# Two attention loops of an encoder layer: the order of turning, scores and maxima, the place of the side work, and the products of v

## The chip, the cores and the metric

The kernel runs on one core of a Trainium2 chip. The metric is the time of one execution on the device in microseconds (us); the median of three runs of the kernel before is 2577.03 us (2576.94 to 2579.33).

A core has four engines that matter here, each with its own queue, and they wait for each other by counters (semaphores): TensorE (PE in the profile) multiplies matrices and turns tiles, VectorE (DVE) and ScalarE (ACT) work on rows and read PSUM, where TensorE writes, GpSimd (POOL) works on rows in SBUF. SyncE (SP) issues most of the transfers.

## The reference

One step of an encoder layer: a feed-forward block, attention of two kinds side by side, and a second feed-forward block, on 1024 prompt rows and 8 streams of 16 new rows. This change touches the attention of the prompt rows only. Each kind has 8 heads; for each head, with `q`, `k`, `v` of 1024 rows (64 columns in v and in fox's q and k, 96 in mla's q and k):

```
s = einsum('bqhd,bkhd->bhqk', q, k) * scale
if decay: s = s + (lq[t] - lk[s])          # "fox", the forgetting attention
s = where(mask, s, -inf)                   # mla: by chunks of 64; fox: s <= t
p = softmax(s)
o = einsum('bhqk,bkhd->bqhd', p, v)
```

Everything is computed in float32. The kernel gets that precision by splitting a number into a high part (a form that TensorE takes in one pass) and a low part, the rest, and adding up products of the parts.

## The kernel before, in words

`mla_prompt` (the latent attention) and `fox_prompt` (the forgetting one) stand in the layer one after the other, with the attention of the sample streams between them. Both run the same loop over 64 row steps: 8 heads n, and in each head 8 row tiles t of 128 rows; `g` counts both. Row tile t sees t + 1 tiles of keys, so a row has 128 to 1024 columns. A row passes through these stations:

- `score(g)` on TensorE: q times k into one of two PSUM places, three products for mla, two for fox, and a small one that adds the mask. It waits until the exponential two rows earlier has read the place.
- `maximum(g)` on VectorE (L1696 and L2015): the negated maximum of the row.
- `exponent(g)` on ScalarE (L1635 and L1955): exp of the row into SBUF, with its sum; a short read-out of the sum follows.
- `flip_row(g)` on TensorE (L1576 and L1901): the weights are turned in groups of up to four tiles, rows 0 to 3 in one group and rows 4 to 7 in two, into one of two PSUM banks. A bank is free when `weights_low` has taken the group before the last.
- `weights_high(g)` on ScalarE (L1644 and L1964) and `weights_low(g)` on VectorE (L1702 and L2021): the high part of a turned group, and the rest.
- `values(n, h, pieces)` on TensorE: weights times v, for the early rows (h = 0, row tiles 0 to 3) and the late ones (h = 1). v's high and low parts stand side by side as 128 weight columns (`vv`), so two passes (weights high, weights low) give both halves of the output in 128 partitions; `take_low` on ScalarE copies the lower 64 partitions out and `copy_out` on VectorE adds the upper ones to them.

The order on each queue is written out by hand. Each engine runs the loop over g from -LEAD, where LEAD is 2: TensorE does score(g+2), then flip_row(g); VectorE does maximum(g+2), then weights_low(g); ScalarE does weights_high(g), then exponent(g+2). Behind these, in certain row steps, stand the pieces of side work:

- The next head's q and k (four pieces, `PREP_STEP`): TensorE turns them (`prep`), ScalarE copies the high part (`high`, L1623 and L1947), VectorE takes the low one (`low`, L1686 and L2010); in fox GpSimd copies the high part once more (`double`).
- v's high part (`v_high` on ScalarE, in `V_STEP`) and low part (`v_low` on GpSimd).
- values: late pieces of the head before in `PV_LATE`, early pieces in `PV_EARLY`.
- The outputs (`LATE_OUT_STEP`, `EARLY_OUT_STEP`): take_low (L1650 and L1970) and copy_out (L1714 and L2033), then `normalise` on GpSimd, which multiplies by the inverse of the sums; `invert` on VectorE makes it, and SyncE spreads it by two transfers.

In fox's last head ScalarE also issues eight loads of the output projection's weights, behind step 0 (`load_next`). The lines of the step constants:

```
PREP_STEP = {1: 0, 2: 1, 3: 2, 4: 3}
PV_LATE = {0: (0, 1), 1: (2, 3), 2: (4, 5), 3: (6, 7)}
PV_EARLY = {6: (0, 1), 7: (2, 3)}
V_STEP, LATE_OUT_STEP, EARLY_OUT_STEP, INVERT_STEP = 3, 4, 0, 6
```

Of the kernel before, what the change touches and what calls it, by code (L numbers as in the profile page):

```python
# [1438 lines left out]
PREP = 4  # L1439
PREP_STEP = {1: 0, 2: 1, 3: 2, 4: 3}  # L1440
PV_LATE = {0: (0, 1), 1: (2, 3), 2: (4, 5), 3: (6, 7)}
PV_EARLY = {6: (0, 1), 7: (2, 3)}
V_STEP, LATE_OUT_STEP, EARLY_OUT_STEP, INVERT_STEP = 3, 4, 0, 6
NP_ROWS = 3
# [14 lines left out]
def mla_prompt(nc, ident, ident_bf, mask_bf, q_rows, kv_rows, krope, acc, early_hi, early_lo, inverse_out, load_next, limit):  # L1459
# [8 lines left out]
    with Tools(nc, "mla") as k:  # L1468
# [43 lines left out]
        with k.block() as block:  # L1512
# [17 lines left out]
            def _(pe):  # L1530
# [73 lines left out]
                for g in range(-LEAD, ROWS):  # L1604
                    n, t = divmod(g, PT)
                    if g + LEAD < ROWS:
                        score(g + LEAD)
                    if g >= 0:
                        flip_row(g)
                        if n + 1 < H and t in PREP_STEP:  # L1610
                            prep(n + 1, PREP_STEP[t])
                        if n and t in PV_LATE:
                            values(n - 1, 1, PV_LATE[t])
                        if t in PV_EARLY:
                            values(n, 0, PV_EARLY[t])
# [3 lines left out]
            def _(act):  # L1619
# [43 lines left out]
                for g in range(-LEAD, ROWS):  # L1663
                    n, t = divmod(g, PT)
                    if g >= 0:
                        weights_high(g)
                    if g + LEAD < ROWS:
                        exponent(g + LEAD)
                    if g >= 0:
                        if n + 1 < H and t in PREP_STEP:  # L1670
                            high(n + 1, PREP_STEP[t])
                        if t == V_STEP:
                            v_high(n)
                        if n and t == EARLY_OUT_STEP:
                            take_low(n - 1, 0)
                        if n and t == LATE_OUT_STEP:
                            take_low(n - 1, 1)
                for h in range(HALVES):
                    take_low(H - 1, h)

            @block.vector
            def _(dve):
# [39 lines left out]
                for g in range(-LEAD, ROWS):  # L1722
                    n, t = divmod(g, PT)
                    if g + LEAD < ROWS:
                        maximum(g + LEAD)
                    if g >= 0:
                        weights_low(g)
                        if n + 1 < H and t in PREP_STEP:
                            low(n + 1, PREP_STEP[t])
                        if n and t == EARLY_OUT_STEP:  # L1730
                            copy_out(n - 1, 0)
                        if n and t == LATE_OUT_STEP:
                            copy_out(n - 1, 1)
                        if t == INVERT_STEP:
                            invert(n)
                for h in range(HALVES):
                    copy_out(H - 1, h)

# [35 lines left out]
def fox_prompt(nc, ident, ident_bf, mask_bf, decay, rows, loaded, acc, v_parts, decayT, inverse_out, load_next):  # L1774
# [11 lines left out]
    with Tools(nc, "fox") as k:  # L1786
# [3 lines left out]
        late_hi, late_lo = [k.sb(f"late_{n}", [P, PT, HALF], F32R) for n in ("hi", "lo")]  # L1790
        vv, low_rows, o_raw, scale_rows = v_parts
        nmax, total = [k.sb(n, [P, ROWS]) for n in ("nmax", "total")]
# [5 lines left out]
        pT_hi, pT_lo = (early_hi[:, :, :], late_hi[:, :, :]), (early_lo[:, :, :], late_lo[:, :, :])  # L1798
        out_of = (turn, out)
        turned, hi_ok, lo_ok, doubled = k.sem("turned"), k.sem("hi_ok"), k.sem("lo_ok"), k.sem("doubled")  # L1800
# [4 lines left out]
        flipped, pt_hi, pt_lo = k.sem("flipped"), k.sem("pt_hi"), k.sem("pt_lo")  # L1805
        v_hi_ok, v_lo_ok, pv_ok, low_out, o_taken = k.sem("v_hi_ok"), k.sem("v_lo_ok"), k.sem("pv_ok"), k.sem("low_out"), k.sem("o_taken")

# [22 lines left out]
        with k.block() as block:  # L1830
# [29 lines left out]
            def _(pe):  # L1860
# [43 lines left out]
                def values(n, h, pieces):  # L1904
                    b = n % 2
                    for c in pieces:
                        if c == 0:
                            pe.wait_ge(pt_lo, groups_through(PT * n + HT * h + HT - 1))
                            pe.wait_ge(v_lo_ok, n + 1)
                            if h:  # L1910
                                if n:
                                    pe.wait_ge(o_copied, 2 * n)
                            elif n + 1 < H:
                                pe.wait_ge(lo_ok, PREP * (n + 2))
                        c0 = max(0, c - HT * h) * P
                        dst = out_of[h][:, c0:HALF]
                        high, low = pT_hi[h][:, c, c0:HALF], pT_lo[h][:, c, c0:HALF]
                        pe.matmul(dst, vv[b][:, c, :], high, start=(c == 0), stop=False)
                        last = pe.matmul(dst, vv[b][:, c, :], low, start=False, stop=(c == HT * (h + 1) - 1))
                        if c == HT * (h + 1) - 1:  # L1920
                            last.then_inc(pv_ok, 1)
# [6 lines left out]
                for g in range(-LEAD, ROWS):  # L1928
                    n, t = divmod(g, PT)
                    if g + LEAD < ROWS:  # L1930
                        score(g + LEAD)
                    if g >= 0:
                        flip_row(g)
                        if n + 1 < H and t in PREP_STEP:
# [8 lines left out]
            def _(act):  # L1943
# [21 lines left out]

                def take_low(n, h):
                    act.wait_ge(pv_ok, 2 * n + h + 1)
                    if n or h:
                        act.wait_ge(o_copied, 2 * n + h)
                    act.activation(low_rows, out_of[h][VD:P, :], ACT.Copy).then_inc(low_out, 1)  # L1970

                def v_high(n):
                    if n >= 2:
                        act.wait_ge(pv_ok, 2 * (n - 1))
                    if n == 0:
                        act.wait_ge(loaded[1], 16)
                    act.activation(vv[n % 2][:, :, 0:VD], v_rows(n), ACT.Copy).then_inc(v_hi_ok, 1)

# [5 lines left out]
                for g in range(-LEAD, ROWS):  # L1984
# [5 lines left out]
                    if g >= 0:  # L1990
                        if n + 1 < H and t in PREP_STEP:
                            high(n + 1, PREP_STEP[t])
                        if t == V_STEP:
                            v_high(n)
                        if n and t == EARLY_OUT_STEP:
                            take_low(n - 1, 0)
                        if n and t == LATE_OUT_STEP:
                            take_low(n - 1, 1)
                        if n == H - 1 and t == 0:
                            act.wait_ge(turned, PREP * H)  # L2000
                            load_next(act)
                for h in range(HALVES):
                    take_low(H - 1, h)

            @block.vector
            def _(dve):
# [22 lines left out]
                def copy_out(n, h):  # L2029
                    dve.wait_ge(low_out, 2 * n + h + 1)  # L2030
                    if n:
                        dve.wait_ge(o_taken, 2 * n + h - 1)
                    dve.tensor_tensor(o_raw[:, h, :], out_of[h][0:VD, :], low_rows, ALU.add).then_inc(o_copied, 1)  # L2033

# [5 lines left out]
                for g in range(-LEAD, ROWS):  # L2040
                    n, t = divmod(g, PT)
                    if g + LEAD < ROWS:
                        maximum(g + LEAD)
                    if g >= 0:
                        weights_low(g)
                        if n + 1 < H and t in PREP_STEP:
                            low(n + 1, PREP_STEP[t])
                        if n and t == EARLY_OUT_STEP:
                            copy_out(n - 1, 0)
                        if n and t == LATE_OUT_STEP:  # L2050
                            copy_out(n - 1, 1)
                        if t == INVERT_STEP:
                            invert(n)
                for h in range(HALVES):
                    copy_out(H - 1, h)

            @block.gpsimd
            def _(pool):
# [13 lines left out]
                def v_low(n):  # L2072
                    pool.wait_ge(v_hi_ok, n + 1)
                    pool.tensor_tensor(vv[n % 2][:, :, VD:2 * VD], v_rows(n), plain(vv[n % 2][:, :, 0:VD]), ALU.subtract).then_inc(v_lo_ok, 1)

# [670 lines left out]
def layer(nc, x_prompt, x_sample, cache_ckv, cache_krope, cache_fk, cache_fv, cache_logf, g1_pre, g1_post, w1_gu, w1_down,  # L2746
# [14 lines left out]
    with Tools(nc, "all") as k:  # L2761
# [55 lines left out]
        with Tools(nc, "mix") as m:  # L2817
# [46 lines left out]
            with Tools(nc, "dec_all") as d:  # L2864
# [7 lines left out]
                sample_attention(nc, ident, ident_bf, mask_bf[:, 2 * P:2 * P + NEW], pair_pick[:, :], own, cache_ckv, cache_krope, cache_fk, cache_fv, fox_rows, ckv_out, acc, fox_prompt_rows, fox_loaded, keys_in, tri[:, :], ones[:, :], logf, decay)  # L2872
                fox_v = Region(nc, "fox_v", xT_at + 2 * PT * FW * 4, 4 * PT * VD * 4 + HALF * 4)
                fox_o = Region(nc, "fox_o", xT_at + 63488, 2 * SEQ * 4)
                v_parts = [[fox_v.take(f"vv{b}", [P, PT, 2 * VD], F32R) for b in range(2)], fox_v.take("low_rows", [VD, HALF])[:, :], fox_o.take("raw", [VD, HALVES, HALF]), fox_o.take("scale_rows", [VD, SEQ])]
                decayT = nc.alloc_sbuf_tensor_at("decayT", [4 * H, SEQ], F32R, offset=places_end + PT * FW * 4)
# [55 lines left out]
```

## Time and profile before

| | |
|---|---|
| median of three runs | 2577.03 us |
| the profiled execution | 2577.59 us, its span 2575.8 us |
| PE busy | 2349.7 us, 91% |
| DVE busy | 1547.3 us, 60% |
| ACT busy | 997.5 us, 39% |
| POOL busy | 820.9 us, 32% |

All numbers of the profile come from one execution. "Busy" is the time in which at least one instruction of an engine runs; matmuls overlap and their ends are modelled, so a busy PE isn't PE at its peak. The mla loop runs from about 1107 to 1298 us of the span, the fox loop from about 1448 to 1648 us. A span of 40 slices has 64 us in each.

### The profile page before, as it was taken

The numbers are of one execution on the slowest core, as the hardware profiler recorded it, in microseconds if no ns is written. First come the engines' busy times: TensorE is split into PE (matmuls) and PEld (weight loads), VectorE is DVE, ScalarE is ACT, GpSimd is POOL, SyncE is SP. The second block draws the span as 40 slices with busy tenths as digits, with TensorE's granted clock in tenths as the row PEclk, the third lists the DMA queues.
The fourth block names the chain that finished last, engine by engine and source line by source line (L and its number), as shares of the span: only waits on it lengthen the run. The fifth ranks groups of instructions, "written<-read, shape, count | busy, mean of one in ns | idle before, by whom it ended". The sixth has DMA issues, their size and how long they took to land. (4 is left out here: it accounts for less than half of the span.)

```text
span 2575.8 us, 41219 instructions
## 1 busy us (share of the span) xinstructions
PE 2349.7 (91%) x14523; PEld 2108.0 (82%) x14523; DVE 1547.3 (60%) x2502; ACT 997.5 (39%) x2013; POOL 820.9 (32%) x647
## 2 busy tenths in 40 slices
PE   5999999999989999878889878796999999999985
PEld 4999999998867789767766666685999999998864
DVE  7766666655587223366643566666766666655565
ACT  6222222233454112466633366534322222233443
POOL 1544444434461000012221032223444444434452
PEclk8999999999999999899989888897999999999998
DMA  4444444367564221010054200223344444456663
GB/s 151 126 151 131 150 141 158 125 202 239 185 220 165 104 72 39 24 38 9 13 214 160 84 10 14 107 98 98 101 158 141 141 145 135 144 190 211 199 208 134
DMA packets 247809, 330.90 MB, mean 128 GB/s; under 512 B 34416, under 2 KB 141040, under 8 KB 245648
## 3 DMA queue, kind: packets, MB, share of 16 engines
q1 hardware_dynamic: 246544, 325.26, 38.4%
q10 hardware_dynamic: 1152, 4.19, 0.4%
q8 instruction: 63, 1.03, 0.2%
q14 instruction: 50, 0.41, 0.0%
HBM read 234.51 MB, written 94.75 MB: 128 GB/s over the span
## 5 line engine op out<-in xcount | busy, mean ns | idle before, releaser
L62 PE MATMUL ffn_bank<-x_hi,ffn_w_w_hi 128*128 128x256 f32 (+1 forms) x2464 | 736.0, 299 | 24.4 <-DVE x_lo L969 23.8
L63 PE MATMUL ffn_bank<-x_lo,ffn_w_w_hi 128*128 128x256 f32 (+1 forms) x2464 | 734.1, 298 | 0.0
L64 PE MATMUL ffn_bank<-x_hi,ffn_w_w_lo 128*128 128x256 f32 (+1 forms) x2464 | 734.0, 298 | 0.0
L62 PEld LDWEIGHTS ffn_bank<-x_hi,ffn_w_w_hi 128*128 128x128 f32 x2464 | 472.4, 192 | 27.0 <-DVE x_lo L969 26.2
L63 PEld LDWEIGHTS ffn_bank<-x_lo,ffn_w_w_hi 128*128 128x128 f32 x2464 | 472.7, 192 | 0.0
L64 PEld LDWEIGHTS ffn_bank<-x_hi,ffn_w_w_lo 128*128 128x128 f32 x2464 | 472.3, 192 | 0.0
L738 POOL TENSOR_TENSOR ffn_split_dn_lo<-ffn_in_dn_raw,ffn_split_dn_hi 128x512 fp32r<-128x512 f32 x176 | 250.7, 1429 | 289.1 <-ACT ffn_split_dn_hi L805 283.5
L724 POOL TENSOR_TENSOR ffn_w_w_lo<-gu_raw,ffn_w_w_hi 128x512 fp32r<-128x512 f32 x176 | 239.6, 1362 | 300.3 <-ACT ffn_w_w_hi L755 300.1
L1001 DVE TENSOR_TENSOR ffn_split_a_lo<-ffn_in_a_raw,ffn_split_a_hi 128x512 fp32r<-128x512 f32 (+2 forms) x176 | 218.5, 1257 | 176.2 <-ACT ffn_split_a_hi L807 176.1
L62 PE MATMUL ffn_bank<-ffn_split_dn_hi,ffn_split_a_hi 128*128 128x512 f32 x704 | 278.7, 396 | 22.8 <-DVE ffn_split_a_lo L1001 18.7
L724 POOL TENSOR_TENSOR ffn_w_w_lo<-ffn_w_s,ffn_w_w_hi 128x512 fp32r<-128x512 f32 x132 | 192.8, 1462 | 299.6 <-ACT ffn_w_w_hi L755 299.6
L63 PE MATMUL ffn_bank<-ffn_split_dn_lo,ffn_split_a_hi 128*128 128x512 f32 x704 | 276.5, 393 | 0.0
L64 PE MATMUL ffn_bank<-ffn_split_dn_hi,ffn_split_a_lo 128*128 128x512 f32 x704 | 276.3, 392 | 0.0
L755 ACT ACTIVATE ffn_w_w_hi<-ffn_w_s 128x512 fp32r<-128x512 f32 x132 | 83.4, 632 | 377.6 <-DVE ffn_w_s L915 298.4
L805 ACT ACTIVATE ffn_split_dn_hi<-ffn_in_dn_raw 128x512 fp32r<-128x512 f32 x176 | 110.9, 630 | 275.5 <-PE ffn_bank L64 223.5
L755 ACT ACTIVATE ffn_w_w_hi<-gu_raw 128x512 fp32r<-128x512 f32 x176 | 110.1, 627 | 276.2 <-PE ffn_bank L64 273.8
L62 PEld LDWEIGHTS ffn_bank<-ffn_split_dn_hi,ffn_split_a_hi 128*128 128x128 f32 x704 | 133.5, 190 | 58.8 <-POOL ffn_split_dn_lo L738 23.4
L960 DVE TENSOR_TENSOR ffn_w_a_st<-ffn_w_u,ffn_w_gate 128x320 f32<-128x320 f32 (+1 forms) x176 | 167.6, 991 | 0.1
L64 PEld LDWEIGHTS ffn_bank<-ffn_split_dn_hi,ffn_split_a_lo 128*128 128x128 f32 x704 | 133.7, 190 | 27.9
L63 PEld LDWEIGHTS ffn_bank<-ffn_split_dn_lo,ffn_split_a_hi 128*128 128x128 f32 x704 | 133.6, 190 | 27.1
L62 PE MATMUL ffn_bank<-in_hi,all_xT_hi 128*128 128x512 f32 (+2 forms) x360 | 131.3, 365 | 6.6 <-DVE all_xT_lo L181 6.6
L63 PE MATMUL ffn_bank<-in_lo,all_xT_hi 128*128 128x512 f32 (+2 forms) x360 | 130.7, 363 | 0.0
(420 smaller groups left out, 4031.0 us busy)
## 6 DMA issues: line engine op xcount, KB each, us to landing
gu_raw<-in_w_ffn_gu SPq DMA_DIRECT2D x88, 512.0 KB, 5.2
ffn_w_w_raw<-in_w_ffn_down SPq DMA_DIRECT2D x22, 1024.0 KB, 4.9
a_rows<-ffn_w_a_st SPq DMA_DIRECT2D x44, 512.0 KB, 2.8
t_rows<-ffn_w_w_raw SPq DMA_DIRECT2D x88, 256.0 KB, 2.3
s_rows<-ffn_w_a_st SPq DMA_DIRECT2D x88, 256.0 KB, 2.4
ffn_in_dn_raw<-in_w_ffn_down SPq DMA_DIRECT2D x88, 256.0 KB, 3.5
ffn_in_dn_raw<-t_rows SPq DMA_DIRECT2D x88, 256.0 KB, 2.8
ffn_in_a_raw<-s_rows SPq DMA_DIRECT2D x88, 256.0 KB, 3.0
```

What stands on the lines that cost most here:

```text
L62: pe.matmul(out, w_hi, x_hi, start=first, stop=False)
L63: pe.matmul(out, w_hi, x_lo, start=False, stop=False)
L64: return pe.matmul(out, w_lo, x_hi, start=False, stop=last)
L724: pool.tensor_tensor(w_lo[n][:, :, :], raw, plain(w_hi[n][:, :, :]), ALU.subtract).then_inc(w_lo_ok, 1)
L738: pool.tensor_tensor(dn_lo[e][:, :], dn_raw[r][:, :], plain(dn_hi[e][:, :]), ALU.subtract).then_inc(dn_lo_ok, 1)
L755: act.activation(w_hi[n][:, :, :], raw, ACT.Copy).then_inc(w_hi_ok, 1)
L805: act.activation(dn_hi[e][:, :], dn_raw[r][:, :], ACT.Copy).then_inc(dn_hi_ok, 1)
L960: dve.tensor_tensor(a_st[at.b][:, col:col + CW[c]], up[c][:, :], gate[c][:, :], ALU.mult).then_inc(prod_ok, 1)
L1001: dve.tensor_tensor(a_lo[e][:, c0:c1], a_raw[r][:, c0:c1], plain(a_hi[e][:, c0:c1]), ALU.subtract).then_inc(a_lo_ok, 1)
```

## The change

It changes the order within a row step on two engines, for both loops: TensorE does flip_row(g) before score(g+2), and VectorE does weights_low(g) before maximum(g+2). ScalarE's order stays. The side work moves to other row steps. In fox v's high and low parts become two tensors of 64 columns, values makes three passes (v high by weights high, v high by weights low, v low by weights high) into 64 partitions, take_low goes, and copy_out is a copy.

```diff
-PREP_STEP = {1: 0, 2: 1, 3: 2, 4: 3}
+PREP_STEP = {0: 0, 1: 1, 2: 2, 3: 3}
 PV_LATE = {0: (0, 1), 1: (2, 3), 2: (4, 5), 3: (6, 7)}
-PV_EARLY = {6: (0, 1), 7: (2, 3)}
-V_STEP, LATE_OUT_STEP, EARLY_OUT_STEP, INVERT_STEP = 3, 4, 0, 6
+PV_EARLY = {5: (0,), 6: (1, 2, 3)}
+V_STEP, LATE_OUT_STEP, EARLY_OUT_STEP, INVERT_STEP = 0, 6, 7, 7
...
 # TensorE, in mla_prompt and in fox_prompt
                     n, t = divmod(g, PT)
+                    if g >= 0:
+                        flip_row(g)
                     if g + LEAD < ROWS:
                         score(g + LEAD)
                     if g >= 0:
-                        flip_row(g)
                         if n + 1 < H and t in PREP_STEP:
...
 # VectorE, in mla_prompt and in fox_prompt
                     n, t = divmod(g, PT)
+                    if g >= 0:
+                        weights_low(g)
                     if g + LEAD < ROWS:
                         maximum(g + LEAD)
                     if g >= 0:
-                        weights_low(g)
                         if n + 1 < H and t in PREP_STEP:
                             low(n + 1, PREP_STEP[t])
-                        if n and t == EARLY_OUT_STEP:
-                            copy_out(n - 1, 0)
                         if n and t == LATE_OUT_STEP:
                             copy_out(n - 1, 1)
+                        if t == EARLY_OUT_STEP:
+                            copy_out(n, 0)
                         if t == INVERT_STEP:
                             invert(n)
-                for h in range(HALVES):
-                    copy_out(H - 1, h)
+                copy_out(H - 1, 1)
...
 # ScalarE, mla_prompt
-                        if n and t == EARLY_OUT_STEP:
-                            take_low(n - 1, 0)
                         if n and t == LATE_OUT_STEP:
                             take_low(n - 1, 1)
-                for h in range(HALVES):
-                    take_low(H - 1, h)
+                        if t == EARLY_OUT_STEP:
+                            take_low(n, 0)
+                take_low(H - 1, 1)
...
 # fox_prompt: values, copy_out; take_low and its calls are taken out
-                        pe.matmul(dst, vv[b][:, c, :], high, start=(c == 0), stop=False)
-                        last = pe.matmul(dst, vv[b][:, c, :], low, start=False, stop=(c == HT * (h + 1) - 1))
+                        pe.matmul(dst, v_hi[b][:, c, :], high, start=(c == 0), stop=False)
+                        pe.matmul(dst, v_hi[b][:, c, :], low, start=False, stop=False)
+                        last = pe.matmul(dst, v_lo[b][:, c, :], high, start=False, stop=(c == HT * (h + 1) - 1))
...
                 def copy_out(n, h):
-                    dve.wait_ge(low_out, 2 * n + h + 1)
+                    dve.wait_ge(pv_ok, 2 * n + h + 1)
                     if n:
                         dve.wait_ge(o_taken, 2 * n + h - 1)
-                    dve.tensor_tensor(o_raw[:, h, :], out_of[h][0:VD, :], low_rows, ALU.add).then_inc(o_copied, 1)
+                    dve.tensor_copy(o_raw[:, h, :], out_of[h]).then_inc(o_copied, 1)
...
```

## Rows read from the trace of the kernel before

**Rows 1.** The page, part 2: TensorE's granted clock in 40 slices.
```profile
PEclk8999999999999999899989888897999999999998
```

**Rows 2.** Windows: stretch, its us, busy us of each engine (instructions), clock, DMA.
```profile
core 0: us, PE busy (x) PEld busy (x) DVE busy (x) ACT busy (x) POOL busy (x), PEclk, DMA share, GB/s
1112.68:1130.78 18.10, 13.68 (x86) 11.13 (x87) 12.10 (x21) 13.13 (x31) 2.10 (x2) 0.95 0.10 36
1130.78:1268.36 137.58, 117.19 (x724) 98.32 (x723) 93.29 (x163) 93.41 (x212) 26.45 (x18) 0.94 0.04 13
1268.36:1285.08 16.72, 14.55 (x91) 11.85 (x89) 11.75 (x21) 11.38 (x29) 3.96 (x3) 1.00 0.07 17
1285.08:1291.57 6.49, 4.68 (x23) 4.27 (x23) 3.45 (x8) 3.97 (x7) 0.48 (x1) 0.74 0.05 13
1456.43:1475.21 18.78, 14.39 (x76) 11.51 (x76) 12.47 (x21) 13.01 (x31) 3.69 (x5) 0.78 0.01 1
1475.21:1617.47 142.26, 111.98 (x650) 92.40 (x649) 93.50 (x163) 93.41 (x211) 40.41 (x42) 0.87 0.04 13
1617.47:1635.49 18.02, 14.33 (x82) 11.55 (x80) 11.72 (x21) 11.15 (x28) 3.93 (x3) 0.91 0.64 248
1635.49:1641.63 6.14, 4.64 (x23) 3.92 (x23) 3.55 (x7) 3.95 (x7) 0.48 (x1) 0.72 0.02 3
1542.06:1548.88 6.82, 5.37 (x23) 5.11 (x24) 3.60 (x9) 3.24 (x7) 3.36 (x3) 0.50 0.01 1
```

**Rows 3.** Waits in fox's stretch: who waited for whom, us, times, longest.
```profile
PE fox_flip L1901 <- DVE fox_late_lo L2021: 25.1, 18, 3.0
```

**Rows 4.** Timeline of ScalarE in mla: start us, us, engine, line, what, [idle before].
```profile
1209.51 0.80 ACT L1635 ACTIVATE mla_p<-mla_scores,mla_nmax 128x640 f32<-128x640 f32 x1
...
1210.29 0.58 ACT L1623 ACTIVATE mla_kT_hi<-mla_turn 64x512 fp32r<-64x512 f32 x1
...
1212.49 0.90 ACT L1635 ACTIVATE mla_p<-mla_scores,mla_nmax 128x768 f32<-128x768 f32 x1
```

**Rows 5.** Timeline of VectorE, the same stretch.
```profile
1210.90 0.68 DVE L1686 SCALAR_TENSOR_TENSOR mla_kT_lo<-mla_turn,mla_kT_hi 64x512 fp32r<-64x512 f32 x1 [0.84 <-ACT mla_kT_hi L1623]
1211.51 0.94 DVE L1696 TENSOR_REDUCE mla_nmax<-mla_scores 128x1 f32<-128x768 f32 x1
```

**Rows 6.** Timeline of ScalarE in fox's last head, behind its issue of loads.
```profile
1626.65 0.38 ACT L1964 ACTIVATE fox_early_hi<-fox_flip 128x256 fp32r<-128x256 f32 x1 [2.74 <-PE fox_flip L1901]
1626.93 0.68 ACT L1955 ACTIVATE fox_p<-fox_scores,fox_nmax 128x512 f32<-128x512 f32 x1
1627.50 0.20 ACT L1955 ACTIVATION_READ_ACCUMULATOR fox_p<-fox_scores,fox_nmax 128x1 f32 x1
1627.59 0.49 ACT L1964 ACTIVATE fox_early_hi<-fox_flip 128x384 fp32r<-128x384 f32 x1
1628.25 0.80 ACT L1955 ACTIVATE fox_p<-fox_scores,fox_nmax 128x640 f32<-128x640 f32 x1 [0.17 <-DVE fox_nmax L2015]
```

**Rows 7.** Timeline of VectorE, the same stretch.
```profile
1627.06 0.42 DVE L2021 TENSOR_TENSOR fox_early_lo<-fox_flip,fox_early_hi 128x256 fp32r<-128x256 f32 x1 [1.85 <-ACT fox_early_hi L1964]
1627.40 0.81 DVE L2015 TENSOR_REDUCE fox_nmax<-fox_scores 128x1 f32<-128x640 f32 x1
```

**Rows 8.** Groups on VectorE in fox's stretch: busy us, mean ns, idle before.
```profile
L2015 DVE TENSOR_REDUCE fox_nmax<-fox_scores 128x1 f32<-128x128 f32 (+3 forms) x64 | 47.9, 749 | 8.0 <-PE fox_scores L1893 7.5
L2021 DVE TENSOR_TENSOR fox_late_lo<-fox_flip,fox_late_hi 128x512 fp32r<-128x512 f32 x64 | 35.3, 583 | 19.6 <-ACT fox_late_hi L1964 19.1
L2021 DVE TENSOR_TENSOR fox_early_lo<-fox_flip,fox_early_hi 128x128 fp32r<-128x128 f32 (+3 forms) x32 | 15.3, 479 | 2.3 <-ACT fox_early_hi L1964 2.2
```

**Rows 9.** Groups on ScalarE, fox's stretch, and the last in mla's.
```profile
L1955 ACT ACTIVATE fox_p<-fox_scores,fox_nmax 128x128 f32<-128x128 f32 (+3 forms) x64 | 47.4, 741 | 27.9 <-DVE fox_nmax L2015 27.8
L1977 ACT ACTIVATE fox_v_vv<-fox_x_rows 128x512 fp32r<-128x512 f32 x8 | 5.0, 619 | 0.0
...
L1650 ACT ACTIVATE all_acc<-mla_turn 64x512 f32<-64x512 f32 x8 | 4.8, 595 | 0.2
```

**Rows 10.** Timeline of TensorE in fox: two passes of values that follow each other.
```profile
1553.91 0.40 PE L1918 MATMUL fox_out<-fox_late_hi,fox_v_vv 128*128 128x512 f32 x1
1554.15 0.40 PE L1919 MATMUL fox_out<-fox_late_lo,fox_v_vv 128*128 128x512 f32 x1
```

More of the change, by code:

```diff
@@ L1790, in fox_prompt @@
         late_hi, late_lo = [k.sb(f"late_{n}", [P, PT, HALF], F32R) for n in ("hi", "lo")]
-        vv, low_rows, o_raw, scale_rows = v_parts
+        v_hi, v_lo, o_raw, scale_rows = v_parts
         nmax, total = [k.sb(n, [P, ROWS]) for n in ("nmax", "total")]
@@ L1798, in fox_prompt @@
         pT_hi, pT_lo = (early_hi[:, :, :], late_hi[:, :, :]), (early_lo[:, :, :], late_lo[:, :, :])
-        out_of = (turn, out)
+        out_of = (turn[0:VD, :], out[0:VD, :])
         turned, hi_ok, lo_ok, doubled = k.sem("turned"), k.sem("hi_ok"), k.sem("lo_ok"), k.sem("doubled")
@@ L1805, in fox_prompt @@
         flipped, pt_hi, pt_lo = k.sem("flipped"), k.sem("pt_hi"), k.sem("pt_lo")
-        v_hi_ok, v_lo_ok, pv_ok, low_out, o_taken = k.sem("v_hi_ok"), k.sem("v_lo_ok"), k.sem("pv_ok"), k.sem("low_out"), k.sem("o_taken")
+        v_hi_ok, v_lo_ok, pv_ok, o_taken = k.sem("v_hi_ok"), k.sem("v_lo_ok"), k.sem("pv_ok"), k.sem("o_taken")
         def turn_bank(n, r):
@@ L1929, in _ @@
                     n, t = divmod(g, PT)
+                    if g >= 0:
+                        flip_row(g)
                     if g + LEAD < ROWS:
@@ L1932, in _ @@
                     if g >= 0:
-                        flip_row(g)
                         if n + 1 < H and t in PREP_STEP:
@@ L1964, in weights_high @@
                         act.activation(hi[:, k0:k1, cols], flip[:, x % 2, 0:(k1 - k0) * P].rearrange("p (k n) -> p k n", n=P), ACT.Copy).then_inc(pt_hi, 1)
[L1966 to L1970, printed above, removed]
                 def v_high(n):
@@ L1976, in v_high @@
                         act.wait_ge(loaded[1], 16)
-                    act.activation(vv[n % 2][:, :, 0:VD], v_rows(n), ACT.Copy).then_inc(v_hi_ok, 1)
+                    act.activation(v_hi[n % 2][:, :, :], v_rows(n), ACT.Copy).then_inc(v_hi_ok, 1)
                 for hf in range(HALVES):
@@ L1994, in _ @@
                             v_high(n)
[L1995 to L1998, printed above, removed]
                         if n == H - 1 and t == 0:
@@ L2001, in _ @@
                             load_next(act)
-                for h in range(HALVES):
-                    take_low(H - 1, h)
             @block.vector
@@ L2041, in _ @@
                     n, t = divmod(g, PT)
+                    if g >= 0:
+                        weights_low(g)
                     if g + LEAD < ROWS:
@@ L2044, in _ @@
                     if g >= 0:
-                        weights_low(g)
                         if n + 1 < H and t in PREP_STEP:
                             low(n + 1, PREP_STEP[t])
-                        if n and t == EARLY_OUT_STEP:
-                            copy_out(n - 1, 0)
                         if n and t == LATE_OUT_STEP:
                             copy_out(n - 1, 1)
+                        if t == EARLY_OUT_STEP:
+                            copy_out(n, 0)
                         if t == INVERT_STEP:
                             invert(n)
-                for h in range(HALVES):
-                    copy_out(H - 1, h)
+                copy_out(H - 1, 1)
             @block.gpsimd
@@ L2073, in v_low @@
                     pool.wait_ge(v_hi_ok, n + 1)
-                    pool.tensor_tensor(vv[n % 2][:, :, VD:2 * VD], v_rows(n), plain(vv[n % 2][:, :, 0:VD]), ALU.subtract).then_inc(v_lo_ok, 1)
+                    pool.tensor_tensor(v_lo[n % 2][:, :, :], v_rows(n), plain(v_hi[n % 2][:, :, :]), ALU.subtract).then_inc(v_lo_ok, 1)
                 for r in range(PREP):
@@ L2872, in layer @@
                 sample_attention(nc, ident, ident_bf, mask_bf[:, 2 * P:2 * P + NEW], pair_pick[:, :], own, cache_ckv, cache_krope, cache_fk, cache_fv, fox_rows, ckv_out, acc, fox_prompt_rows, fox_loaded, keys_in, tri[:, :], ones[:, :], logf, decay)
-                fox_v = Region(nc, "fox_v", xT_at + 2 * PT * FW * 4, 4 * PT * VD * 4 + HALF * 4)
+                fox_v = Region(nc, "fox_v", xT_at + 2 * PT * FW * 4, 4 * PT * VD * 4)
                 fox_o = Region(nc, "fox_o", xT_at + 63488, 2 * SEQ * 4)
-                v_parts = [[fox_v.take(f"vv{b}", [P, PT, 2 * VD], F32R) for b in range(2)], fox_v.take("low_rows", [VD, HALF])[:, :], fox_o.take("raw", [VD, HALVES, HALF]), fox_o.take("scale_rows", [VD, SEQ])]
+                v_parts = [[fox_v.take(f"{n}{b}", [P, PT, VD], F32R) for b in range(2)] for n in ("hi", "lo")] + [fox_o.take("raw", [VD, HALVES, HALF]), fox_o.take("scale_rows", [VD, SEQ])]
                 decayT = nc.alloc_sbuf_tensor_at("decayT", [4 * H, SEQ], F32R, offset=places_end + PT * FW * 4)
```

## The prediction

> **What bounds the kernel now.** I read the page's clock line first: TensorE's granted clock dips from 9 to 8 tenths in slices 23 to 26, the forgetting attention [rows 1]. Then the stretches, cut where the exponential of row 0 of a head starts. The latent attention ("mla") takes 22.9 us a head (137.58 over six) and the forgetting one ("fox") 23.7 (142.26 over six). In these TensorE is busy 117.19 and 111.98 us, VectorE and ScalarE only 93 each [rows 2]. So no engine is full: a head lasts as long as a ring of waits between them.
>
> The waits name one gap in that ring: TensorE's turning of fox's weights waits 25.1 us, 18 times, up to 3.0 us, for VectorE's low parts [rows 3]. The half-rate stretch 1542.06:1548.88 (granted 0.50, the lower level) follows such a gap [rows 2].
>
> Second, the order that paces the steps with q/k work. ScalarE runs exp at 1209.51 (0.80), then the k copy at 1210.29 (0.58); VectorE takes its low part at 1210.90 (0.68), then the maximum at 1211.51 (0.94); ScalarE's next exp starts at 1212.49 [rows 4, 5]. That is the whole period, 2.98 us: exp, copy, low, maximum, each waiting for the one before. The low parts of the weights (L1702) are not in it. VectorE does them behind the maximum while ScalarE does exp. In the old order they are hidden.
>
> **The change part by part.** I write hi(t) and lo(t) for the two parts of the turned weights of row t, max and exp for row t+2.
>
> *VectorE's order.* lo(t) now stands ahead of max(t+2). ScalarE's order stays hi(t), exp(t+2), copy, hi(t+1). So exp waits for max, max stands behind lo(t), lo(t) waits for hi(t), and hi(t+1) stands behind exp. Everything is serial: hi, lo, max, exp, copy, hi. Only the second half of hi, and the low part of q/k beside the next hi, still overlap.
>
> The trace shows this chain once, in fox's last head, where ScalarE came late: hi at 1626.65, lo at 1627.06, max at 1627.40, next exp at 1628.25 [rows 6, 7]. So hi to lo costs 0.03, max follows lo with 0.08 of overlap, exp starts 0.04 after max, and ScalarE's next hi (1627.59) starts 0.1 before the exp's read-out ends.
>
> Sum for one head, eight rows, from fox's groups [rows 8, 9], mla taken as equal:
> - From the start of hi to the start of lo: 0.63 at rows 5, 6, 7 (a copy of 512 columns out of PSUM is 0.60, as L1650 [rows 9], and the hop); 0.41 at row 1, whose hi is 0.38 [rows 6]; about 0.3 at row 0, an estimate from 0.38 and 0.49 at 256 and 384 columns [rows 6]; at rows 2 to 4 the q/k low part is later than hi: it starts 0.13 after (0.1 and the hop) and takes 0.68 less 0.08 of overlap, 0.73. In all 4.8.
> - lo (35.3 + 15.3)/8 = 6.3; max 47.9/8 less eight overlaps of 0.08 = 5.35; exp 47.4/8 and eight hops of 0.04 = 6.25.
> - Four q/k copies at 0.58 [rows 4] less 0.1 = 1.9; v's copy, now in step 0, 0.62 [rows 9] less 0.1 = 0.5.
>
> Together 25.1 us a head.
>
> *TensorE's order.* Turning ahead of scores, and it runs up to a step ahead: scores need only exp of row t, two steps old. Its longest wait is then for lo of the row before: 1 to 2 us, not 3. Ring unaffected.
>
> *Steps moved.* The q/k work goes to steps 0 to 3, where max and exp are shorter; that is in the sum. The early outputs go to step 7 of their own head, the late ones to step 6. In fox this is one VectorE copy each, which lies beside exp and the next hi: nothing. A PSUM copy of this shape is not in the trace; its price lies between v's 0.62 and the 0.68 of a pass over 512 columns, I take 0.68; cover gone, twice that a head. In mla ScalarE's copy of the lower half (L1650, 0.60 [rows 9]) stands between exp and hi, with 0.14 of edges, twice: 1.5; behind it VectorE's sum delays lo of the next row 0 by 0.4. So 27.0 a head in mla. Both ends: 0 if hidden, 2.6 if both sums also come behind. GpSimd's v part comes behind four doublings and one scaling, about step 5, where TensorE asks for it; late by a little it only delays values that nobody awaits yet. SP's spreading starts a step later, the scaling needs it five steps on.
>
> *Three passes in fox.* A head's values cover 4608 columns, nine times 512; a pass of 512 starts 0.24 after the last [rows 10]: +2.1 us of TensorE a head. TensorE has busy 18.7 of 23.7 with half-rate time in it, about 17 without; 19 of 25.1 still fits. A pass with 64 weight columns is not in the trace: between 0 and 0.47 (twice 0.24, the lower level), I take 0.24, same streamed columns. Hidden except after the last row: 6.5 passes, +1.5, against ScalarE's 0.6 removed.
>
> *Sum* against the rows of before [rows 2]:
> - mla head 0 to row 0 of head 1: 18.10. New: 1.0 until hi(0) starts (an estimate: exp and read-out of 128 columns, one turning), and 25.1 less the last 3.1 (rest of step 6, and step 7) = 23.0. +4.9.
> - mla, six heads: 6 x 27.0 - 0.7 (head 0 has no late output) - 137.58 = +23.7.
> - mla head 7 to exp of row 7: without q/k work 2.35 less, up to exp 3.1 less: 27.0 - 5.45 = 21.55 against 16.72. +4.8.
> - mla tail to the last lo: 1.1 for exp, 4.0 for row 6's hi and lo (0.63, 0.68), a turning of about 0.75, row 7's hi and both its lo parts (0.63, 1.3): 5.1 against 6.49. -1.4.
> - fox head 0: 1.0 + 22.0 against 18.78: +4.2. Six heads: 150.6 - 142.26 = +8.3. Head 7: 25.1 - 5.45 = 19.6, and ScalarE's issue of the eight w_out loads, which stopped hi for 2.74 [rows 6] and now stands in the ring, some 3: 22.6 against 18.02, +4.5. Tail 5.1 against 6.14, values +0.9: 0.
>
> mla +32, fox +17: +49 us. The profiled execution took 2577.59 around its span of 2575.8; 0.56 above the median of 2577.03. So 2577 + 49 = **2626 us**, about 1.9% slower. With 24 hops a head known to some 0.04, its own range is 2610 to 2642 (1 us in each of 16 heads).
>
> **The rivals.**
> *A, faster: the gap decides.* If rows' maxima come early enough all the same, the turning no longer waits, and the clock stays up. For it: the waits of rows 3, and the dip of rows 1. Against it: the order on VectorE, and the one place where the trace shows it. Price: 25.1 us of waits in fox and as much again at most in mla, given back less what the third pass takes, about 40: 2537. It decides if hi(t) is done when VectorE gets there and exp(t+2) is not behind it, so that max never stands in line.
> The Trainium skill, "TensorE: Matmul & The Clock Gate", section "Why this matters for your kernels", asks for no idle gaps over about 3 us between bursts of matmuls, or the clock falls to half; by that rule closing the gap gives clock back. The trace agrees that the half rate follows the 3 us gap. By the clock column, 0.13 and 0.06 lost over 142 and 138 us are 27 us at most, thus 2550 by that rule alone; I hold that this time isn't on the path.
>
> *B, slower by less: the outputs hide in mla.* If ScalarE's lower-half copies fall into time that ScalarE waits anyway, 1.9 x 7 = 13 go: 2613. For it: such copies stood in idle time before. Against it: in the new order ScalarE idles ahead of exp, and they come behind it.
>
> *C, slower by more: TensorE joins the ring.* With three passes and waits of 1 to 2 us in most steps, its clock could fall to the lower level in parts of many heads; a step with two values pieces and scores then takes longer than the ring. At 2 us in seven fox heads and 0.5 in mla's: +18, 2644. For it: fox stands at 0.87 already. Against it: its gaps become shorter than those that a dip followed.
>
> *D, no change.* Waits trade places: what the shorter steps 0 to 3 and the freed step 4 give back equals what lo adds. For it: the 4 us step of before, with the late output in it, goes. Against it: the sum would have to be wrong by 49. 2577.
>
> **How the numbers follow.** Forecast 0.68, B 0.12, C 0.13, A 0.05, D 0.02. The range reaches over B and C: 2602 to 2650. A measurement of this kernel tells about 0.2% from no change. Faster 0.05, same 0.02, slower 0.93.
>
> **What would show it.** Right: VectorE's rows in the order lo, max, with ScalarE's exp waiting for max in nearly every row (fox's and mla's exp idle of some 20 to 30 us grows to over 60 each); 25 us a head in fox and 27 in mla; TensorE's wait for lo split into many short ones; the clock column of the stages up, and the time worse in spite of it. Wrong: heads under 23 us, or exp not waiting for max, or mla's heads no longer than fox's (then B), or half-rate stretches in most heads (C).

## The result, and the profile after

The changed kernel takes 2642.97 us (median of 4 runs, 2641.98 to 2644.0): 1.0259 times the kernel before (95% interval [1.0237, 1.028]), slower by 66 us. The forecast was 2626 us (+49) and the range 2602 to 2650. The direction holds and so does the ring on VectorE; 17 us were missing. The profiled execution took 2644.0 us around a span of 2642.1, 66.4 more than before's, so the trace accounts for the whole.

The page of after, part 2: TensorE's granted clock. Beside [rows 1], where slices 23 to 26 (fox) dip to 8 and slices 18 to 20 (mla) stand at 9, mla's slices 18 to 20 are now at 8, and of fox's 23 to 26 the two in the middle are back at 9.
```profile
PEclk9999999999999998988889899898899999999998
```

Windows of after, cut and headed like [rows 2]: mla's head 0, its six heads, its head 7; the same for fox; last the end of one full-rate stretch and the half-rate stretch behind it.
```profile
1113.43:1136.50 23.07, 17.42 (x97) 14.22 (x98) 12.71 (x22) 12.61 (x31) 2.15 (x2) 0.85 0.05 18
1136.50:1304.94 168.44, 126.06 (x722) 102.94 (x721) 92.43 (x161) 90.33 (x210) 24.93 (x17) 0.87 0.04 10
1304.94:1326.37 21.43, 17.61 (x95) 14.12 (x94) 11.62 (x20) 11.09 (x27) 4.43 (x3) 0.84 0.05 14
1498.47:1521.71 23.24, 16.74 (x92) 12.89 (x92) 13.02 (x22) 12.64 (x32) 3.70 (x5) 0.81 0.01 2
1521.71:1678.23 156.52, 121.58 (x722) 90.93 (x721) 92.62 (x162) 82.81 (x198) 38.93 (x41) 0.91 0.04 11
1678.23:1700.54 22.31, 17.33 (x85) 12.61 (x84) 11.54 (x20) 9.77 (x25) 4.34 (x3) 0.80 0.56 201
1192.00:1193.50 1.50, 0.74 (x7) 0.56 (x5) 0.59 (x1) 1.45 (x5) 0.00 (x0) 0.99 0.00 0
1193.50:1200.30 6.80, 4.61 (x16) 3.65 (x17) 3.75 (x9) 3.59 (x10) 1.52 (x1) 0.50 0.06 15
```

Against [rows 2], with the forecast in brackets: mla head 0 +5.0 (4.9), six heads +30.9 (23.7), head 7 +4.7 (4.8); fox head 0 +4.5 (4.2), six heads +14.3 (8.3), head 7 +4.3 (4.5); everything outside these stretches +2.7 (-1.4). VectorE and ScalarE have no more work than before. The heads are longer because they wait.

The waits of after in the two stages (who waited for whom: us, times, longest). The first two lines are ScalarE's exp, which waited 27.8 us in fox before [rows 9]; the last two are TensorE's turning and answer to [rows 3].
```profile
ACT mla_p L1636 <- DVE mla_nmax L1696: 92.9, 62, 2.2
ACT fox_p L1957 <- DVE fox_nmax L2005: 91.9, 64, 3.2
PE mla_flip L1576 <- DVE mla_late_lo L1702: 41.1, 30, 2.2
PE fox_flip L1901 <- DVE fox_late_lo L2011: 34.0, 26, 2.4
```
The same two waits in mla, in the kernel before:
```profile
ACT mla_p L1635 <- DVE mla_nmax L1696: 18.0, 33, 1.0
PE mla_flip L1576 <- DVE mla_late_lo L1702: 20.7, 8, 2.7
```

One step with q work, timeline of VectorE and then of ScalarE in after's mla (answering to [rows 4, 5]). Low part of the weights, then maximum, then exp, then the q copy, then hi: the weights' low part (L1702) now stands ahead of the maximum, and the period from exp to exp is 3.58 us.
```profile
1206.56 0.69 DVE L1686 SCALAR_TENSOR_TENSOR mla_qT_lo<-mla_turn,mla_qT_hi 96x512 fp32r<-96x512 f32 x1 [1.43 <-ACT mla_qT_hi L1624]
1207.17 0.68 DVE L1702 TENSOR_TENSOR mla_early<-mla_flip,mla_early 128x512 fp32r<-128x512 f32 x1
1207.77 0.94 DVE L1696 TENSOR_REDUCE mla_nmax<-mla_scores 128x1 f32<-128x768 f32 x1
```
```profile
1205.16 0.79 ACT L1636 ACTIVATE mla_p<-mla_scores,mla_nmax 128x640 f32<-128x640 f32 x1 [1.57 <-DVE mla_nmax L1696]
...
1205.95 0.58 ACT L1624 ACTIVATE mla_qT_hi<-mla_turn 96x512 fp32r<-96x512 f32 x1
1206.42 0.59 ACT L1645 ACTIVATE mla_early<-mla_flip 128x512 fp32r<-128x512 f32 x1
1208.74 0.90 ACT L1636 ACTIVATE mla_p<-mla_scores,mla_nmax 128x768 f32<-128x768 f32 x1 [1.73 <-DVE mla_nmax L1696]
```

Which step is longer than the ring? The mean time between the exps of rows r and r+1 over heads 1 to 6 (from the timelines; r = 0 to 7, where row 8 is row 0 of the next head; then the sum, one head):
```
before mla  3.27 1.41 2.64 3.01 2.98 3.23 4.08 2.32 = 22.93
after  mla  3.26 2.66 4.35 3.29 3.58 4.01 3.81 3.11 = 28.07
before fox  3.70 1.35 2.64 2.87 2.98 3.34 4.08 2.76 = 23.71
after  fox  2.63 1.55 4.01 3.27 3.70 4.01 3.80 3.11 = 26.09
```
By the forecast's terms the step from row 2 to row 3 is 3.05: exp 0.57, the q copy 0.48 and v's copy 0.52 net of overlap, hi to lo 0.41, lo 0.34 net, max and its hop 0.73. It is 4.35 in mla and 4.01 in fox. The other seven steps together are as forecast: 23.72 against 27.0 - 3.05 = 23.95, and 22.08 against 25.1 - 3.05 = 22.05.

That step in one head, timeline of TensorE in after's mla (in brackets the idle time before, and what ended it):
```profile
1191.25 1.06 PE L1576 MATMUL mla_flip<-all_ident,mla_p 128*128 128x128 f32 x8 [1.78 <-DVE mla_late_lo L1702]
...
1194.37 0.45 PE L1576 MATMUL mla_flip<-all_ident,mla_p 128*128 128x128 f32 x1 [1.63 <-DVE mla_late_lo L1702]
...
1197.23 1.06 PE L1540 MATMUL mla_turn<-all_ident,up_rows_q_rows 128*96 128x128 f32 x4 [1.32 <-DVE mla_o_raw L1714]
...
1199.37 0.63 PE L1594 MATMUL mla_out<-mla_late_lo,mla_vv 128*128 128x512 f32 x1
1199.79 0.63 PE L1576 MATMUL mla_flip<-all_ident,mla_p 128*128 128x128 f32 x2
```
Three gaps of 1.3 to 1.8 us follow each other. The granted clock falls to 0.50, the lower level, at 1193.5 and stays there to 1200.3 (last two windows above). That is 0.8 us into the second gap, which began at 1194.37 - 1.63 = 1192.74; the third gap comes at the lower level already. The first two gaps wait for lo. The third waits for VectorE's sum of the early output (`mla_o_raw`): the moved steps put it in step 7, right ahead of q's turning into the same bank in step 0. At the lower level a values pass takes 0.63 instead of 0.40 [rows 10], and the turning behind these passes is late. ScalarE's view of the same time: hi(1) waits for the turning, and the exps of rows 2 and 3 are 4.11 apart.
```profile
1197.85 0.58 ACT L1636 ACTIVATE mla_p<-mla_scores,mla_nmax 128x384 f32<-128x384 f32 x1 [1.18 <-DVE mla_nmax L1696]
...
1200.46 0.38 ACT L1645 ACTIVATE mla_early<-mla_flip 128x256 fp32r<-128x256 f32 x1 [0.94 <-PE mla_flip L1576]
1201.96 0.69 ACT L1636 ACTIVATE mla_p<-mla_scores,mla_nmax 128x512 f32<-128x512 f32 x1 [1.12 <-DVE mla_nmax L1696]
```
Over the whole of mla hi of the early rows waits 5.3 us for turnings, and the maximum hardly waits for scores:
```profile
ACT mla_early L1645 <- PE mla_flip L1576: 5.3, 7, 0.9
DVE mla_nmax L1696 <- PE mla_scores L1567: 2.2, 5, 0.6
```

### The profile page after: what moved, and what is told of

The parts are those of the page before. It is cut to its first block and busy times, and to the rows that moved or that the text cites. A ratio compares the mean times of both kernels' runs of the same rounds, so it can differ in the third digit from the quotient of the medians.

```text
span 2642.1 us, 41379 instructions
## 1 busy us (share of the span) xinstructions
PE 2383.4 (90%) x14619; PEld 2119.6 (80%) x14619; DVE 1548.1 (59%) x2502; ACT 980.5 (37%) x1997; POOL 821.7 (31%) x647
## 5 line engine op out<-in xcount | busy, mean ns | idle before, releaser
L64 PE MATMUL ffn_bank<-in_hi,all_xT_lo 128*128 128x512 f32 (+2 forms) x360 | 131.2, 364 | 0.0
```

Of the source, the lines that this page charges most:

```text
L64: return pe.matmul(out, w_lo, x_hi, start=False, stop=last)
```

## The experiments

Theory: VectorE's new order closes the ring hi, lo, max, exp, copy, hi, and this alone is the loss. First rival: TensorE's order does it. Second (C of the prediction): the ring is as forecast, and the 17 us above it are the half clock that comes with the new gaps. All ratios are to the kernel before, with their 95% intervals. What a step from one kernel to another costs is the difference of their ratios times 2577 us, where nothing else is said.

**The two orders, each alone and each undone.** The edit in both functions, here VectorE's; TensorE's is the same with `score(g + LEAD)` and `flip_row(g)`:
```
-  if g >= 0:
-      weights_low(g)
   if g + LEAD < ROWS:
       maximum(g + LEAD)
+  if g >= 0:
+      weights_low(g)
```

After with VectorE's order undone:

> The changed kernel, with one thing undone: VectorE takes the maximum of row t+2 ahead of the low parts of row t again, in both loops. TensorE's new order, the moved side work and the three passes stay. If the serial ring on VectorE and ScalarE (low, maximum, exp, next high part) costs the time, the loss of 66 us goes nearly whole: 2555 to 2600 us, with the maxima no longer behind the low parts. If TensorE's turning ahead of scores, or the third pass and the half clock that go with it, cost the time, it stays at 2620 or above.

The kernel before with VectorE's order alone:

> The kernel before, with only VectorE's order changed: low parts of row t ahead of the maximum of row t+2. If the ring costs the time: its sum is about 27 us a head in both loops (with the lower-half copies of the outputs in the chain in fox too), so 2577 + 6 x 4 + 6 x 3 + some 17 for the first and last heads = 2630 to 2660 us. If VectorE's order is harmless and TensorE's order or the moved work is the cause, it stays within 20 us of 2577.

The kernel before with TensorE's order alone:

> The kernel before, with only TensorE's order changed: turning of row t ahead of the scores of row t+2. The ring theory gives it little: the maximum now waits for scores that stand behind a turning, 0 to 1 us in the four rows with two groups: 2570 to 2610 us. If TensorE's order were the main cause it would be 2620 or above.

After with both orders undone (moved steps and fox's third pass stay):

> The changed kernel with both orders as before; what stays of the change is the moved side work and fox's three passes. With q/k work in the steps of short rows the chain maximum, exp, copy, low is about 1 us a head shorter, and the late output no longer stands in a step with a long maximum (4.1 us before): 1.5 to 2.5 us a head less than before, 2535 to 2560 us. If the third pass on TensorE costs what it adds (2.1 us a head in fox), that is 2555 to 2580. If moving the work costs time, it is above 2580.

After with TensorE's order undone:

> The changed kernel with TensorE's order put back (scores of row t+2 ahead of the turning of row t); VectorE's new order, the moved work and the three passes stay. With max behind the low parts, scores are not awaited, so if the serial ring alone sets the time, TensorE's order is worth nothing here: 2620 to 2645 us, and the steps between the exponentials of rows 3 to 7 as in the changed kernel (3.2, 3.6, 4.0, 3.8 us). If TensorE's order costs here what it costs beside the old order of VectorE (about 57 us), the time falls to about 2590.

Measured:
```
                          scores first (old)                turning first
steps as before
  max first (old)         2577                              c 2600.95  1.0094 [1.0077, 1.0112]
  lo first                b 2651.57  1.0296 [1.0279, 1.0313]   (not run)
steps moved, third pass in fox
  max first (old)         d 2555.11  0.9916 [0.9899, 0.9932]   a 2612.61  1.0157 [1.0123, 1.019]
  lo first                e 2663.35  1.0337 [1.0319, 1.0356]   after 2642.97  1.0259 [1.0237, 1.028]
```
VectorE's order costs 76 us alone (b) and 108 from d to e. In b exp waits for max in nearly every row, with nothing moved, and heads take 27.28 (mla) and 27.42 (fox):
```profile
ACT mla_p L1635 <- DVE mla_nmax L1696: 86.9, 62, 2.1
```
With both orders undone that wait is nearly gone (waits of d, mla; heads 21.23 and 21.50):
```profile
ACT mla_p L1635 <- DVE mla_nmax L1695: 11.3, 17, 1.0
```
TensorE's order isn't free either: 24 us alone (c), 62 from d to a. A second ring shows there, which the prediction did not have. The turning stands in line until VectorE's lo of the row before is done, the scores stand behind the turning, and with max ahead of lo the maximum waits for these scores. Waits of a in mla, where heads take 24.98 (24.13 in fox):
```profile
ACT mla_p L1636 <- DVE mla_nmax L1696: 68.4, 57, 3.5
DVE mla_nmax L1696 <- PE mla_scores L1567: 45.1, 33, 4.2
```
This is why undoing VectorE's order in after (a) gives back 26 us and not nearly all of the 66, as was expected (2555 to 2600 us): a second ring, not much shorter, stands behind the first. The theory holds for what sets after's time, and its "alone" doesn't: either order by itself makes the kernel slow.

Once lo is first, though, the turning first is worth 20 us (e to after). Both expectations of e, 2620 to 2645 and about 2590, were missed. In e ScalarE's hi waits for turnings that stand behind scores, and scores in turn for exp. Waits of e in mla, where after has 5.3 us in 7 of the first:
```profile
ACT mla_early L1644 <- PE mla_flip L1576: 17.9, 14, 2.4
PE mla_scores L62 <- ACT mla_p L1635: 15.7, 18, 1.5
```
The clock is lower in e as well (0.84 over the six heads of mla, against 0.87), so part of these 20 us can be the clock; no run parts the two. So the costs don't add: from d, TensorE's order alone costs 62 us, VectorE's alone 108, and both together 88.

**The half clock.** Extra products fill TensorE's gaps ahead of rows 0 to 2; the next scores overwrite their bank. fox has the same with its own operands.
```
   for c0 in range(0, cols, HALF):        # score(g) of mla
+  for _ in range(4 if n and t < 3 else 0):
+      pe.matmul(scores[:, g % 2, 0:HALF], qT_hi[b][0:QW, t*P:t*P+P], kT_hi[b][0:QW, 0:HALF], start=True, stop=True)
```

> The changed kernel with more work on TensorE: four products of 512 columns ahead of the scores of rows 0, 1 and 2 of each head but the first, into the place that the scores then overwrite. They fill its idle gaps of 1.3 to 1.9 us before row 3's scores. If the half clock behind these gaps is what makes the step from row 2's to row 3's exponential 4.35 us (mla) and 4.0 (fox) in place of the ring's 3.0, that step falls to 3.0 to 3.4 and the time by 8 to 15 us, in spite of 2.8 us more work a head. If it is the amount of TensorE's work in that step, or its order, the time stays or grows by up to 20 us.

Measured: 2628.26 us, 1.0208 [1.0191, 1.0225]: 14.7 us less than after by the medians, 13 by the ratios, with more work. Windows of this kernel over the six heads of mla and of fox:
```profile
1136.19:1297.50 161.31, 130.14 (x794) 106.81 (x793) 91.73 (x161) 89.68 (x209) 24.91 (x17) 0.99 0.04 11
1514.45:1664.78 150.33, 131.03 (x794) 100.83 (x793) 92.27 (x162) 82.46 (x198) 39.57 (x41) 0.97 0.04 12
```
The clock is 0.99 and 0.97 where after has 0.87 and 0.91, and the stretches last 161.31 and 150.33 us: the forecast said 161.3 and 150.6. The step from row 2 to row 3 fell to 3.24 and 3.03, the others stayed. In the head shown above it is 3.03, and hi(1) starts without a wait for the turning. Timeline of ScalarE:
```profile
1195.09 0.58 ACT L1638 ACTIVATE mla_p<-mla_scores,mla_nmax 128x384 f32<-128x384 f32 x1 [1.18 <-DVE mla_nmax L1698]
...
1196.66 0.37 ACT L1647 ACTIVATE mla_early<-mla_flip 128x256 fp32r<-128x256 f32 x1
1198.12 0.69 ACT L1638 ACTIVATE mla_p<-mla_scores,mla_nmax 128x512 f32<-128x512 f32 x1 [1.09 <-DVE mla_nmax L1698]
```

**The outputs, and the third pass.** mla gets fox's three passes, so that ScalarE's copies of the lower halves go; once on the filled kernel (in the ring), once on d (out of it).
```
-  pe.matmul(dst, vv[b][:, c, :], high, start=(c == 0), stop=False)
-  last = pe.matmul(dst, vv[b][:, c, :], low, start=False, stop=...)
+  pe.matmul(dst, v_hi[b][:, c, :], high, start=(c == 0), stop=False)
+  pe.matmul(dst, v_hi[b][:, c, :], low, start=False, stop=False)
+  last = pe.matmul(dst, v_lo[b][:, c, :], high, start=False, stop=...)
...
-  take_low(n - 1, 1)      # ScalarE, and take_low(n, 0) too; o_raw becomes a plain copy on VectorE
```

> The changed kernel with the filling products of the run before (full clock held), and three passes in mla too, so that ScalarE's copy of the lower half and the sum behind it leave the chain. If these copies stand in the ring as the forecast had them (0.73 twice and 0.4), a head of mla falls from 26.9 to 25.0 us and the time by 12 to 15 us against the kernel with the filling alone (2628): 2613 to 2617. If they hide in ScalarE's waits (rival B), or the third pass takes it back on TensorE, it stays at 2624 to 2632.

> Both old orders with the change's rest, and three passes in mla too, so that ScalarE's copy of the lower half and the sum behind it go in mla as well. By the ring the maximum is not behind these copies in the old order, so little is won: 2545 to 2560 us. If ScalarE's copies stand in the chain as in the new order (1.9 us a head), 2537 to 2543. If the third pass makes TensorE the bound in mla, 2565 or more.

Measured: i 2616.61 us, 1.016 [1.0146, 1.0174], 11.7 less than the filled kernel by the medians; its six heads of mla (first window below) take 150.39, 10.9 less. g 2556.12 us, 0.9923 [0.9907, 0.9939], no different from d as a whole. In the ring the two copies cost 1.8 us a head, and the third pass is hidden: the heads of mla are down to 25.07, the ring's length in fox. Out of the ring it isn't hidden: all six heads of mla take 21.7 in g (second window). Of d's six, four take 20.7 and two, with a dip of the clock, 22.3 (third window). So heads that no dip touches are about 1 us longer with the third pass, net of the copies that it saves. That g's total is the same may be its higher clock.
```profile
1136.00:1286.39 150.39, 135.29 (x867) 107.88 (x866) 92.60 (x162) 82.41 (x198) 25.58 (x17) 1.00 0.04 12
1134.18:1264.37 130.19, 119.52 (x794) 96.58 (x793) 93.47 (x162) 84.94 (x199) 25.04 (x17) 1.00 0.05 13
1135.68:1263.06 127.38, 112.05 (x723) 94.43 (x722) 93.10 (x162) 91.89 (x210) 24.95 (x17) 0.97 0.05 14
```

**What the moved steps do alone.** h is the kernel before with after's step constants and the calls of the outputs moved; l moves the late output's step only.
```
-PREP_STEP = {1: 0, 2: 1, 3: 2, 4: 3}
+PREP_STEP = {0: 0, 1: 1, 2: 2, 3: 3}                          # h
-PV_EARLY = {6: (0, 1), 7: (2, 3)}
+PV_EARLY = {5: (0,), 6: (1, 2, 3)}                            # h
-V_STEP, LATE_OUT_STEP, EARLY_OUT_STEP, INVERT_STEP = 3, 4, 0, 6
+V_STEP, LATE_OUT_STEP, EARLY_OUT_STEP, INVERT_STEP = 0, 6, 7, 7   # h
+V_STEP, LATE_OUT_STEP, EARLY_OUT_STEP, INVERT_STEP = 3, 6, 0, 6   # l
...
```

> The kernel before with only the side work moved (q/k and v of the next head, values, outputs); both orders and fox's two passes with the copy of the lower half as before. If the moved work is what makes both old orders with the change's rest 19 us faster than before, this takes 2550 to 2562 us. If fox's three passes (no copy of the lower half on ScalarE) make the gain, it stays at 2570 to 2580.

> The kernel before with one constant changed: the late outputs of a head stand in step 6 in place of step 4. If taking them out of the step with a maximum of 1.2 us and the last q/k piece is a good part of what the moved work gives (28 us), the step from row 6's to row 7's exponential falls from 4.1 to about 3.4 us and the time by 6 to 10 us: 2567 to 2571. If the place of the q/k work is all of it, the time stays within 3 us of the kernel before.

Measured: h 2547.7 us, 0.9893 [0.9877, 0.991]; l 2558.43 us, 0.9933 [0.9919, 0.9947]. h is the fastest kernel of the study, 28 us under before and 2 under its expected range; l gains 17 us where 6 to 10 were expected. h's six heads, mla and fox:
```profile
1131.42:1258.88 127.46, 112.12 (x723) 94.33 (x722) 93.17 (x162) 91.79 (x211) 25.03 (x17) 0.97 0.05 14
1464.82:1594.00 129.18, 104.61 (x649) 84.85 (x648) 93.28 (x162) 91.88 (x210) 38.91 (x41) 0.95 0.05 14
```
The late output by itself gives 17 of the 28: the step from row 6 to 7 falls from 4.08 to 3.46 and the one from row 0 to 1 in mla from 3.27 to 2.70. Between h (two passes in fox) and d (three) lie 6 us with overlapping intervals, and their six heads of fox take 129.18 and 128.97 us; whether the third pass costs something in fox with the old orders stays open.

**An attempt to shorten h.** The q/k copy a step later and ahead of exp, so that exp would not be followed by it, and VectorE's low part a step later too. All early values also go to step 6. Against h:
```
+SPLIT_STEP = {1: 0, 2: 1, 3: 2, 4: 3}
-PV_EARLY = {5: (0,), 6: (1, 2, 3)}
+PV_EARLY = {6: (0, 1, 2, 3)}
...
   weights_high(g)                       # ScalarE
+  if n + 1 < H and t in SPLIT_STEP:
+      high(n + 1, SPLIT_STEP[t])
   exponent(g + LEAD)
-  if n + 1 < H and t in PREP_STEP:
-      high(n + 1, PREP_STEP[t])
...
   weights_low(g)                        # VectorE
-  if n + 1 < H and t in PREP_STEP:
-      low(n + 1, PREP_STEP[t])
+  if n + 1 < H and t in SPLIT_STEP:
+      low(n + 1, SPLIT_STEP[t])
```

> The kernel with the side work moved alone, and one thing more: ScalarE copies the turned q and k of the next head one step later and ahead of the exponential, and VectorE takes its low part one step later. If the chain exp, copy, low, maximum paces the four steps with q/k work also in the faster kernel (2.5 to 3.2 us each), the copy (0.58) leaves it and each of these steps falls by about 0.5: 1.5 to 2.5 us a head, 2510 to 2530. If TensorE's scores set these steps by now (the maximum of row 3 waits for them in mla), it stays at 2540 to 2550.

Measured: 2665.64 us, 1.0346 [1.0332, 1.0361], 117 us above h and a clear miss. The turned q and k share one bank; with its low part taken a step later, TensorE's next turning waits for it, and the scores stand behind the turning. The waits say so; what the moved early values add was not tested. Waits of j in mla:
```profile
DVE mla_nmax L1696 <- PE mla_scores L1568: 96.8, 35, 4.8
...
PE mla_turn L1543 <- DVE mla_qT_lo L1686: 25.8, 14, 2.0
```

## Why the prediction was right, and where it was short

- *The ring on VectorE:* shown. It was written down as 25.1 us a head in fox and 27.0 in mla; with the clock held up the runs give 25.06 and 26.89. Exp's wait for max grew to 92.9 and 91.9 us (over 60 was forecast). Heads 0 and 7, with the loads' issue in the ring, came within 0.3 us of their terms.
- *TensorE's order, "ring unaffected", "1 to 2 us, not 3":* the step that failed. The waits did split (25.1 us in 18 became 34.0 in 26, longest 2.4), but their sum grew, and in mla it went from 20.7 to 41.1 us. The gaps brought the lower clock, and by it the turning came late for hi in the step from row 2 to 3 (hi waits for it 5.3 us in mla, in seven rows). The scores, late as well, are hardly waited for: 2.2 us in five times. And with max first the order has a ring of its own, 62 us from d to a.
- *The clock, "up":* right in fox's six heads (0.87 to 0.91), wrong in mla (0.94 to 0.87). This is rival C's mechanism on top of the forecast. I held against it that the gaps are shorter than those a dip had followed, and gave it 0.13 and 18 us; taking it away gave 13 to 15. It sits in both stages (1.2 us a head in mla, 1.0 in fox), not mainly in fox as I had put it. So it is in part luck that C's 2644 lies 1 us from the measurement: C had 14 us in fox and 4 in mla, where the runs show 6 and 7 and another 4 outside the heads. C's sign, half-rate stretches in most heads, doesn't tell the two kernels apart, as fox had them before (0.87). Their place in the head differs: the one of [rows 2] began some 20 us behind the exp of row 0, the one shown here 1.7 us. What the place is worth was not tested.
- *Outputs in mla (rival B):* refuted. They cost 1.8 us a head in the ring, forecast 1.9.
- *Third pass hidden:* right in the ring: fox's filled heads need 25.06, and mla's with three passes 25.07. With the old orders it costs mla about 1 us a head.
- *Rival A (the gap decides):* refuted. The longest wait fell from 3.0 to 2.4 and the kernel got slower by 66. The Trainium skill, "TensorE: Matmul & The Clock Gate", section "Why this matters for your kernels", names gaps over about 3 us; in the trace of after gaps of 1.78 and 1.63 were enough for the lower level, so to stay under that figure does not keep the clock here.
- *Rival D (no change)* is out by 66 us, but what it had for it is real. I costed the moved steps inside the new ring and saw no gain; with the old orders they give 28 us, which the two rings ate.
- *What stays:* the twelve inner heads missed by 13.1 us, and the filled kernel's are 13.3 shorter, so that part of the 17 is the clock. Behind the last exp of each loop the last lo ends after 5.14 and 5.15 us (the two lines below, from the exps at 1326.37 and 1700.54), forecast 5.1. The other 4 us lie ahead of, between and behind the loops, mostly in code that the change leaves as it was, and were not taken apart.

```profile
1330.22 1.29 DVE L1702 TENSOR_TENSOR mla_late_lo<-mla_flip,mla_late_hi 128x512 fp32r<-128x512 f32 x2 [0.38 <-ACT mla_late_hi L1645]
1704.40 1.29 DVE L2011 TENSOR_TENSOR fox_late_lo<-fox_flip,fox_late_hi 128x512 fp32r<-128x512 f32 x2 [0.39 <-ACT fox_late_hi L1966]
```

## What to carry over

When two engines pass a row back and forth, write the instructions of one step in each engine's own order and follow who waits for whom once round: an operation that was off the ring (lo, behind max) joins it with its full length, and its predecessors' too, if it is put ahead of one that is on it. Orders on two engines have to be judged together, since each decides what the other's queue waits for: TensorE's new order cost 24 us alone, and beside VectorE's the kernel with it was 20 us faster. A long wait named by the profile (3.0 us here) is not the bound for being long; ask first whether it is on the ring, and after the change whether the new gaps keep the clock.

## Not expected of the hardware

Gaps well under the 3.0 us of [rows 3] were enough for the lower clock: in the head shown it came 0.8 us into a gap of 1.63, after one of 1.78. Nor did the stretch of [rows 2] follow its gap, as the prediction read it: it began at 1542.06, 1.5 us into the gap that this turning ended (TensorE, the kernel before).
```profile
1543.51 1.73 PE L1901 MATMUL fox_flip<-all_ident,fox_p 128*128 128x128 f32 x7 [2.98 <-DVE fox_late_lo L2021]
```
And work that is of no use paid: 144 extra instructions in the two six-head stretches (722 to 794 matmul records in each) lifted the clock from 0.87 and 0.91 to 0.99 and 0.97 and made the kernel 14.7 us faster.
